# Stick-breaking attention turned round: queries on the partitions, sigmoids and a running product in place of softplus sums

## The chip, the core and the metric

The kernel runs on one core of one Trainium2 chip. The metric is device time in microseconds (us) of one execution. The engines are named as in the profile: PE is TensorE (matmuls; PEld its weight loads), DVE is VectorE, ACT is ScalarE, POOL is GpSimd, SP issues most DMAs. SBUF is the memory in which tiles lie (up to 128 partitions times a free dimension), PSUM the eight banks into which PE writes.

## The reference

One layer over 528 prompt rows (16 learned meta tokens and 512 rows) and 32 sample rows with 1024 cached keys: an input projection, a convolution branch, attention, an output projection, a router, 32 experts, a last norm. What the change touches is this:

```
z = q.k / sqrt(64);  vis = key before query
log_keep = where(vis, log_sigmoid(-z), 0)
later = reverse_cumsum(log_keep) - log_keep
w = where(vis, exp(log_sigmoid(z) + later), 0);   o = w @ v          # 8 heads of 64
b_out = o * rsqrt(mean(o*o over the head) + eps) * g_sb
a_out = silu(layernorm(causal_dwconv(u)))                            # 31 taps, 512 channels
x = x + concat(a_out, b_out) @ w_out
```

So the weight of a key is its own sigmoid times the product of sigmoid(-z) of all keys between it and the query. After that come the router (an RMS norm, 36 logits a row, the choice of 2 of 32 experts) and, for every pair of experts, a gather of rows, two matmuls by weights of 3 MB an expert, and a scatter.

## The kernel before

It is one program with the order of each engine's instructions written out by hand; semaphores join the engines. Its stages, with the lines of the profile:

- **Input projection**, up to 144 us: PE L983. DVE meanwhile runs 94 of the 124 convolution taps (L1857, `tap`): each multiplies 590 columns of `u` by one weight a partition and adds `conv`, both in SBUF.
- **Attention**, 144 to 253 us. Keys are on the partitions, queries in the free dimension. A step is one block of 128 keys, either of a pair of heads against up to 512 queries (16 such, `many`) or of all 8 heads for 32 queries (14 such, `few`: the 32 sample rows against 9 blocks, the last 16 prompt rows against 5). For a step PE makes scores in a PSUM bank (`scores`, L1054, L1073) and masks them (L1057); ACT does Abs, Exp, Ln (`softplus_parts`, L1614 to L1618); DVE joins them (`softplus`, L1935); POOL adds up what earlier blocks gave (L786 to L800); PE subtracts the sums over later keys with a triangular matrix (`reduce_later`, L1092 to L1101); ACT takes Exp (`weights`, L1606); PE multiplies by the values (`weigh`, L1116, L1133). The head norm of a pair needs sums over partitions, so it is another matmul (`head_sums`, L1168) with three ACT and three DVE passes. The 30 taps left are spread over the steps by `TAPS_STEP`. The layernorm's mean and variance lie in the steps: POOL adds the four channel tiles, and PE sums over partitions once for each (L1141, L1150).
- **Output projection and router**, 253 to 347 us. `project(c, ks)` (L1211) adds eight 128-row parts `ks` for chunk `c` of 128 rows: parts 4 to 7 are the attention's, 0 to 3 the convolution's. Each part is two 128x512 matmuls, and a plain f32 matmul is two records in the profile. PE's order is parts 4 to 7 of chunks 0 and 1 and parts 4 and 5 of chunk 2, then `turn_co` (L1185), then the rest of chunks 0, 1, 2 and chunks 3 and 4, with transposes (L1264) and logits (L1281) of rows already done in between.
- **Experts**, 347 to 557 us, 16 pairs; seven slots for weights are loaded ahead of their use, and from slot to slot SP waits for the pair that used it. The first weights are issued after the last attention step (L570), the eighth and later ones after the first gather of rows.
- **End**, 557 to 594 us: both expert rows of a token and the residual are added and normed.

Of the kernel before, what the change touches and what calls it, by code (L numbers as in the profile page):

```python
# [20 lines left out]
P = 128  # L21
# [31 lines left out]
TAPS_STEP = (1, 2, 2, 1, 2, 2, 1, 2, 2, 1, 3, 2, 2, 1, 2, 1, 2, 2, 0, 0, 0, 0, 3)  # L53
MEAN_AT = 26
LAG = 4
# [7 lines left out]
def build(nc, x_prompt, x_sample, cache_k, cache_v, cache_conv, meta, g_mix, w_in, conv_w, conv_b,  # L63
          ln_g, ln_b, g_sb, w_out, g_ffn, w_rg, b_rg, w_re, b_re, w_ei, w_eo, g_fin,
          y_p, y_s, nk_p, nv_p, ncv_p, nk_s, nv_s, ncv_s):
    with ExitStack() as ctx:
# [33 lines left out]
        ntri = negs[:, 0:P]  # L100
        nones = negs[:, P:2 * P]
        identb = sb("identb", [P, P], BF16)
        negb = sb("negb", [P, P], BF16)
# [6 lines left out]
        eps = sb("eps", [P, 1])  # L110
# [30 lines left out]
        qpair = part(21568, 2 * NI * 64).rearrange("p (a i t) -> p a i t", a=2, i=NI)  # L141
# [13 lines left out]
        za = [two(1024 * b) for b in range(2)]  # L155
        el = [two(2048 + 1024 * b) for b in range(3)]
        wt = [two(5120 + 1024 * b) for b in range(3)]
        cs = [two(8192 + 1024 * b) for b in range(2)]
        cs_few = [part(13824 + 256 * b, 256) for b in range(2)]
        osq = [part(19008 + 512 * b, 512) for b in range(2)]  # L160
        orn = [part(20032 + 512 * b, 512) for b in range(2)]
        orn2 = part(21056, 512)
        ot = part(21568, 256)
        otsq = part(21824, 256)
        headsum = part(24192, P)
        ko = [part(lo, 512) for lo in (20032, 20544, 22080, 22592, 23104)]
# [146 lines left out]
        ln_summed = sem("ln_summed")  # L313
# [20 lines left out]
        few_copied = sem("few_copied")
# [68 lines left out]
        N_CONST = 16  # L403
# [6 lines left out]
        few, many = [], []  # L410
        for unit, (q0, p0, blocks) in enumerate([(S0, 32, 9), (512, 0, 5)]):
            for n in range(blocks):
                own = n == 0
                b = blocks - 1 - n
                st = dict(unit=unit, n=HEADS * 32, first=own, last=n == blocks - 1,
                          rows=(p0, p0 + 32) if own else (0, P), q0=q0, p0=p0, b=b, own=own)
                few.append(st)
        for i in range(NI):
            for b in range(3, -1, -1):
                many.append(dict(pair=i, b=b, n=512 - P * b, first=b == 3, last=b == 0, rows=(0, P)))  # L420

        for lst, bufs in ((few, cs_few), (many, cs)):
            for j, st in enumerate(lst):
                st.update(cs=bufs[j % 2], old=bufs[(j - 1) % 2], before=lst[j - 1] if j else None)
        steps, a, b = [], list(few), list(many)
        while a or b:
            steps += [a.pop(0) for _ in range(min(2, len(a)))]
            if b:
                steps.append(b.pop(0))
# [3 lines left out]
        sums = [sum(not st["last"] for st in steps[:s + 1]) for s in range(NS)]  # L433

        order = list(steps)
        order.insert(MEAN_AT, dict(ln="mean"))
        NQ = len(order)
        for q, st in enumerate(order):
            st["q"], st["bank"] = q, (2, 4, 6)[(NQ - 1 - q) % 3]
        few_end = few[-1]["q"]  # L440
        pair_end = [many[4 * i + 3]["q"] for i in range(NI)]

        NORM_AT = (few_end + 6, few_end + 9, few_end + 13)
        assert all(NORM_AT[i] >= pair_end[i] + 4 for i in range(3)) and NORM_AT[2] == NQ + 1
        SUM_BANK = (1, 1, 1, 0)

        CK_AT = {0: 2, 1: 3, 3: 4, 4: 5, 6: 6, 7: 7}
        CK_BANK = (0, 1, 3, 7, 3, 7, 3, 7)
        for q, n in CK_AT.items():
            assert all(p["q"] > q + 1 for p in few if p["unit"] == 0 and not p["own"] and p["b"] == 7 - n)  # L450


        KO_AT = {0: 10, 1: 13, 2: 13, 3: 19, 4: 21}
        KO_BANK = (3, 7, 3, 3, 7)
        KO_COPIED = {0: 9, 1: 12, 2: 13, 3: 18, 4: 19}
        for c in range(NC):
            assert all(st["bank"] + 1 != KO_BANK[c] or "pair" not in st
                       for st in order[8:KO_AT[c]] if "s" in st)

        def step_at(q):  # L460
            return order[q] if 0 <= q < NQ and "s" in order[q] else None

        def scored(st):
            if "pair" in st:
                return ps[:, st["bank"]:st["bank"] + 2, 0:st["n"]]
            return ps[st["rows"][0]:st["rows"][1], st["bank"], 0:st["n"]]

        def of_step(t, st):
            if "pair" in st:
                return t[:, :, 0:st["n"]]  # L470
            return t[st["rows"][0]:st["rows"][1], 0, 0:st["n"]]
# [1871 lines left out]
```

## Time and profile before

| | us |
|---|---|
| runs of the kernel before | 595.35, 593.17, 595.15 (median 595.15) |
| span of the profiled execution, first to last instruction | 594.1 |
| median of the runs over that span: what lies around it | about 1.05 |
| PE busy / DVE / ACT / POOL | 542.8 / 289.6 / 166.8 / 105.8 |
| granted TensorE clock, mean | 0.972 |
| DMA moved | 148.93 MB |

The profiled execution's own time is its span with that 1.05 us around it, about 595.15 us. PE is busy for 91% of the span, but its stages have different limits, so busy shares over the whole span say little; the rows below are taken by stage. Matmul times overlap (they are pipelined), so the time of a row of PE is best read from the chain of waits, where rows follow one another.

### The profile page before, as it was taken

The numbers are of one execution on the slowest core, as the hardware profiler recorded it, in microseconds if no ns is written. First come the engines' busy times: TensorE is split into PE (matmuls) and PEld (weight loads), VectorE is DVE, ScalarE is ACT, GpSimd is POOL, SyncE is SP. The second block draws the span as 40 slices with busy tenths as digits, with TensorE's granted clock in tenths as the row PEclk, the third lists the DMA queues.
The fourth block names the chain that finished last, engine by engine and source line by source line (L and its number), as shares of the span: only waits on it lengthen the run. The fifth ranks groups of instructions, "written<-read, shape, count | busy, mean of one in ns | idle before, by whom it ended". The sixth has DMA issues, their size and how long they took to land.

```text
span 594.1 us, 7819 instructions
## 1 busy us (share of the span) xinstructions
PE 542.8 (91%) x3097; PEld 330.3 (56%) x3098; DVE 289.6 (49%) x500; ACT 166.8 (28%) x280; POOL 105.8 (18%) x134
## 2 busy tenths in 40 slices
PE   6999999999999999799999799999999878888994
PEld 5779999998766644344554663444443323333331
DVE  2862999998868557362464852111112110011147
ACT  4513123222766776462210201111111111101113
POOL 3100000313431342300101121112112111011003
PEclk9999999999999999799999689999999999889998
DMA  8804745302403600049752879999999999999995
GB/s 294 223 2 148 239 145 172 114 1 57 165 19 89 255 0 1 0 117 421 278 213 88 302 265 400 424 423 424 424 425 417 428 423 422 417 423 421 412 365 171
DMA packets 44763, 148.93 MB, mean 251 GB/s; under 512 B 7124, under 2 KB 23532, under 8 KB 36279
## 3 DMA queue, kind: packets, MB, share of 16 engines
q1 hardware_dynamic: 40263, 139.63, 61.0%
q0 software_dynamic: 4464, 8.80, 3.9%
q8 instruction: 25, 0.41, 0.3%
q14 instruction: 11, 0.09, 0.0%
HBM read 136.29 MB, written 19.59 MB: 262 GB/s over the span
## 4 chain that ended last, share of the span: by engine, by line
PE 62%; DMA 19%; DVE 7%; ACT 4%; SPq 3%; issue 3%; POOL 2%; DVEq 0%; POOLq 0%; ACTq 0%
PE ps L983 17%; DMA big<-in_w_expert_out 12%; PE ps L1211 9%; PE ps L1398 8%; PE ps L1423 5%; DMA cw<-h_dram,low 4%; PE ps L948 3%; PE ps L1095 2%; SPq L642 2%; PE ps L1092 2%; PE ps L1379 2%; DMA y_dram<-cw,low 1%; DVE big L1935 1%; PE ps L1054 1%; PE ps L936 1%
## 5 line engine op out<-in xcount | busy, mean ns | idle before, releaser
L1857 DVE SCALAR_TENSOR_TENSOR big<-low,cwt,big 128x590 f32<-128x590 f32 x120 | 94.2, 841 | 0.4
L2233 DVE TENSOR_TENSOR low<-low,ps 128x256 f32<-128x256 f32 x16 | 6.7, 422 | 172.3 <-ACT low L1706 172.3
L1398 PE MATMUL ps<-big,low 128*64 128x512 f32 x320 | 85.0, 593 | 3.5 <-issue 2.3
L983 PE MATMUL ps<-cw_r 128*128 128x280 f32 x256 | 72.3, 292 | 0.0
L983 PE MATMUL ps<-low_r,cw_r 128*128 128x280 f32 x256 | 72.2, 292 | 0.0
L983 PE MATMUL ps<-cw_r,big_r 128*128 128x280 f32 x256 | 72.1, 291 | 0.0
L1423 PE MATMUL ps<-big,low 128*64 128x512 f32 x160 | 47.0, 630 | 11.7 <-DMA big<-in_w_expert_out 4.8
L1211 PE MATMUL ps<-cw,low 128*128 128x512 f32 x128 | 56.5, 594 | 0.0
L1398 PEld LDWEIGHTS ps<-big,low 128*64 128x64 f32 x320 | 29.8, 137 | 45.7 <-issue 45.7
L983 PEld LDWEIGHTS ps<-cw_r 128*128 128x128 f32 x256 | 47.2, 188 | 0.4 <-issue 0.4
L983 PEld LDWEIGHTS ps<-cw_r,big_r 128*128 128x128 f32 x256 | 47.3, 188 | 0.0
L983 PEld LDWEIGHTS ps<-low_r,cw_r 128*128 128x128 f32 x256 | 47.2, 188 | 0.0
L1717 ACT ACTIVATE cw<-ps,low 128x1024 f32<-128x1024 f32 x16 | 17.8, 1115 | 98.1 <-PE ps L1423 98.1
L1398 PE MATMUL ps<-low 128*64 128x512 f32 x128 | 42.3, 593 | 0.2 <-issue 0.2
L1211 PEld LDWEIGHTS ps<-cw,low 128*128 128x128 f32 x128 | 23.9, 190 | 28.2 <-issue 28.1
L1706 ACT ACTIVATE low<-ps 128x256 f32<-128x256 f32 x16 | 6.2, 384 | 108.3 <-PE ps L1398 108.3
L836 POOL DMA_INDIRECT cw<-h_dram,low x16 | 16.5, 1033 | 94.5 <-PE ps L1379 82.9
L848 POOL DMA_INDIRECT y_dram<-cw,low x15 | 15.2, 1012 | 101.0 <-ACT cw L1717 101.0
L1423 PEld LDWEIGHTS ps<-big,low 128*64 128x64 f32 x160 | 14.9, 144 | 31.6 <-issue 31.6
L1935 DVE SCALAR_TENSOR_TENSOR big<-ps,big 128x256 f32<-128x256 f32 (+4 forms) x30 | 19.0, 633 | 27.4 <-ACT big L1618 27.4
L1398 PE MATMUL ps<-cw,low 128*64 128x512 f32 x64 | 28.2, 593 | 1.9 <-issue 1.9
L728 POOL TENSOR_TENSOR stat<-stat,nhalf 128x1 f32<-128x1 f32 (+1 forms) x15 | 15.0, 1005 | 83.1 <-DVE stat L2078 35.4
(285 smaller groups left out, 849.1 us busy)
## 6 DMA issues: line engine op xcount, KB each, us to landing
big<-in_w_expert_in SPq DMA_DIRECT2D x16, 2048.0 KB, 19.8
big<-in_w_expert_out SPq DMA_DIRECT2D x20, 1024.0 KB, 24.3
big<-in_w_in SPq DMA_DIRECT2D x20, 512.0 KB, 5.7
low<-in_w_expert_out SPq DMA_DIRECT2D x8, 1024.0 KB, 30.9
low<-in_w_expert_in SPq DMA_DIRECT2D x4, 2048.0 KB, 23.1
cw<-in_w_expert_in SPq DMA_DIRECT2D x4, 2048.0 KB, 26.8
low<-in_w_expert_in SPq DMA_DIRECT2D x4, 1536.0 KB
big<-in_w_expert_in SPq DMA_DIRECT2D x6, 1024.0 KB, 32.2
```

The costliest lines, as they stand in the source:

```text
L642: sp.dma_start(wi[e % WI_SLOTS][:, ks], w_ei[0, e].rearrange("(p k) n -> p k n", p=P)[:, ks]).then_inc(landed, 16)
L728: pool.tensor_tensor(t, t, nhalf[0:t.shape[0], :].broadcast_to(list(t.shape)), ALU.pow).then_inc(rstd_ready, 1)
L836: pool.indirect_dma_start(out=xg_of(g), out_offset=None, in_=h2_dram, in_offset=bass.IndirectOffsetOnAxis(ap=rows_of[:, g, 0:1].bitcast(U3 ...
L848: pool.indirect_dma_start(out=y_dram, out_offset=bass.IndirectOffsetOnAxis(ap=rows_of[:, g, 1:2].bitcast(U32), axis=0), in_=yg[b], in_offs ...
L948: mm = pe.matmul(ps[:, 4 + c % 2, :], h[:, k, cols], wts[:, k, :], start=m == 0 and k == 0, stop=m == 2 and k == KD - 1, skip_group_check= ...
L983: return pe.matmul(ps[:, proj_bank(j) + half, 0:PROJ], w[:, k, :], h[:, k, cols], start=first, stop=last, skip_group_check=True)
L1211: mm = pe.matmul(ps[0:w, OUT_BANK[c] + n, :], mixt[:, k, P * c:P * c + w], wout[:, k, 512 * n:512 * n + 512], start=k == LATE[0], stop=k = ...
L1398: mm = pe.matmul(ps[TILE * half:TILE * half + TILE, gu_bank(g), :], xt[:, k, TILE * half:TILE * half + TILE], wi_at(2 * g + half, k), star ...
L1423: mm = pe.matmul(ps[TILE * half:TILE * half + TILE, 4 + m, :], gact_t[:, k, TILE * half:TILE * half + TILE], wo[(2 * g + half) % WO_SLOTS] ...
L1717: act.activation((yg_end if g == PAIRS - 1 else yg[b]).rearrange("p (m n) -> p m n", m=2), ps[:, 4:6, :], ACT.Copy, scale=tab[:, g, 2:3]). ...
L1857: ins = dve.scalar_tensor_tensor(conv[:, i, :], u[:, i, j:j + CW], cwt[:, i, j:j + 1], conv[:, i, :], ALU.mult, ALU.add)
L1935: dve.scalar_tensor_tensor(of_step(el[s % 3], st), scored(st), 0.0, of_step(za[s % 2], st), ALU.max, ALU.add).then_inc(el_ready, 1)
```

## The change

**Queries go on the partitions.** A step is now a pair of heads for one block of 128 queries against all its keys at once: 128, 256, 384 or 512 keys (16 steps), or all heads of the 32-row units against 512 keys (3 steps) and against their own 32 keys (2 steps). 21 steps replace 30, in one list `order` of 24 places with three places for transposes of the new keys (`ko`). In a step ACT takes sigmoid(-z) (`keeps`) and sigmoid(z) (`betas`) from PSUM; DVE makes the running product over the keys backwards, one `tensor_tensor_scan` for each head (`running_products`), with both inputs the same SBUF tile; POOL multiplies the two (`weights`); PE turns the weights with 128x128 transposes into PSUM (`turn_weights`), ACT copies them out (`copy_weights`), and PE multiplies by the values with 64 columns a matmul (`weigh`). The triangular matmuls, the Abs, Exp and Ln and POOL's sums are gone.

**The head norm is made in rows**: ACT copies and squares (`outputs`), DVE reduces over the 64 columns of each head, POOL takes the power -0.5, DVE scales, PE turns the result and DVE writes it with its gain to `mixt`. **Layernorm** moves behind the attention: PE sums all four channel tiles (8 matmuls for the mean, 8 for the variance, where 2 and 2 stood), and ACT makes the squares. **Projection**: all four attention parts of chunks 0, 1 and 2 stand ahead of the layernorm (24 matmuls), where 20 stood. **Taps**: one for each place, the last 6 behind the loop. The load of the fourth expert's first matrix waits for `mixb_ready`.

```diff
-TAPS_STEP = (1, 2, 2, 1, 2, 2, 1, 2, 2, 1, 3, 2, 2, 1, 2, 1, 2, 2, 0, 0, 0, 0, 3)
-MEAN_AT = 26
-LAG = 4
+TAPS_STEP = (1,) * 30
+TURN_LAG, SUM_LAG, OUT_LAG = 3, 4, 5
+MEANS_LAG, ROOT_LAG, NORM_LAG, IN_LAG = 6, 7, 8, 9
...
+        groups = [many(0), few(1, 512, 0, 512) + few(0, S0, 32, PAST), many(1), many(2), many(3)]
+        order = groups[0] + [dict(ko=0)] + groups[1] + [dict(ko=1)] + groups[2] + [dict(ko=2)] + groups[3] + groups[4]
...
+            def weights(st):
+                s, lo, n = st["s"], st["lo"], st["n"]
+                w = wts[s % 4][:, :, 0:n]
+                pool.wait_ge(beta_ready, s + 1)
+                pool.wait_ge(left_ready, 2 * s + 2)
+                pool.tensor_tensor(w, w, st["left"][:, :, lo + 1:lo + n + 1], ALU.mult).then_inc(w_ready, 1)
...
+            def keeps(st):
...
+                act.activation(keep[s % 3][:, :, 0:n], ps[:, st["bank"]:st["bank"] + 2, 0:n], ACT.Sigmoid, scale=-1.0).then_inc(keep_ready, 1)
+            def betas(st):
...
+                act.activation(wts[s % 4][:, :, 0:n], ps[:, st["bank"]:st["bank"] + 2, 0:n], ACT.Sigmoid).then_inc(beta_ready, 1)
...
+            def running_products(st):
...
+                for a in range(2):
+                    k = keep[s % 3][:, a, 0:n][:, ::-1]
+                    start = t[:, a, lo + n:lo + n + 1] if "few" in st and not st["own"] else 1.0
+                    dve.tensor_tensor_scan(t[:, a, lo:lo + n][:, ::-1], k, k, start, ALU.mult, ALU.min).then_inc(left_ready, 1)
...
+            for q in range(NQ + IN_LAG):
+                if group_at(q - NORM_LAG) is not None:
+                    heads_normed(group_at(q - NORM_LAG))
+                if step_at(q):
+                    running_products(step_at(q))
+                if group_at(q - MEANS_LAG) is not None:
+                    head_means(group_at(q - MEANS_LAG))
+                if group_at(q - IN_LAG) is not None:
+                    outputs_in(group_at(q - IN_LAG))
+                for _ in range(TAPS_STEP[q] if q < len(TAPS_STEP) else 0):
+                    tap(NI)
...
+            for q in range(NQ + SUM_LAG):
+                if q < NQ:
+                    if step_at(q):
+                        scores(step_at(q))
+                    else:
+                        turn_ko(order[q])
...
+                if step_at(q - TURN_LAG):
+                    turn_weights(step_at(q - TURN_LAG))
+                if step_at(q - SUM_LAG):
+                    weigh(step_at(q - SUM_LAG))
+                if group_at(q - IN_LAG) is not None:
+                    turn_out(group_at(q - IN_LAG))
+                if q == NQ:
...
+                    project(0, LATE[0:4])
+            for g in range(len(groups)):
+                if group_end[g] + IN_LAG >= NQ + SUM_LAG:
+                    if g == len(groups) - 1:
+                        pe.wait_ge(wtt_ready, NS)
+                        project(1, LATE[0:4])
+                    turn_out(g)
+            pe.wait_ge(mixb_ready, NC)
+            project(2, LATE[0:4])
+            mean()
+            variance()
...
             project(0, LATE[4:])
             project(1, LATE[4:])
             turn_h2(0)
-            project(2, LATE[2:], (0,))
+            project(2, LATE[4:], (0,))
```

DVE, the last stretch of the attention before: joins of softplus (L1935, one input in PSUM), layernorm (L1907) and head norms (L1977 to L1979).

```order
L1935 SCALAR_TENSOR_TENSOR big<-ps,big 128x2x128
L1940 COPY low<-ps 128x512
L1935 SCALAR_TENSOR_TENSOR big<-ps,big 128x2x256
L1947 TENSOR_TENSOR big<-low 128x512
L1907 TENSOR_TENSOR low<-big 128x576 x2
L1935 SCALAR_TENSOR_TENSOR big<-ps,big 128x2x384
L1907 TENSOR_TENSOR low<-big 128x576 x2
L1935 SCALAR_TENSOR_TENSOR big<-ps,big 128x1024
```

DVE at the same place now, the four steps of 512 keys. L1855 is the scan (the listing names it so), L1782 a tap, L1861 and L1862 the head means, L1869 the norm, L1881 the write to `mixt`.

```order
L1855 SCALAR_TENSOR_TENSOR big<-big 128x512 x2
L1861 TENSOR_REDUCE stat_h<-big 128x8
L1862 TENSOR_SCALAR stat_h<-stat_h 128x8
L1782 SCALAR_TENSOR_TENSOR big<-low,cwt,big 128x590
L1855 SCALAR_TENSOR_TENSOR big<-big 128x512 x2
L1782 SCALAR_TENSOR_TENSOR big<-low,cwt,big 128x590
L1869 TENSOR_TENSOR big<-big,stat_h 128x512
L1855 SCALAR_TENSOR_TENSOR big<-big 128x512 x2
L1782 SCALAR_TENSOR_TENSOR big<-low,cwt,big 128x590
L1855 SCALAR_TENSOR_TENSOR big<-big 128x512 x2
L1881 TENSOR_TENSOR low<-ps,vt 128x4x128
```

The join that read PSUM has become two scans over SBUF for each step, and a tap, which reads SBUF twice, stands behind each.

POOL in the attention before, from the first step of 384 queries of a pair on (L789 copies a block's own part, L790 and L800 add to earlier sums).

```order
L789 COPY big<-big 128x2x128
L790 TENSOR_TENSOR big<-big 128x2x128
L800 TENSOR_TENSOR big<-big 128x256 x2
L789 COPY big<-big 128x2x128
L790 TENSOR_TENSOR big<-big 128x2x256
L800 TENSOR_TENSOR big<-big 128x256 x2
```

POOL now, all of the loop (L724 the products of `weights`, L703 the roots):

```order
L724 TENSOR_TENSOR big<-big 128x2x128 x4
L724 TENSOR_TENSOR big<-big 128x2x32
L724 TENSOR_TENSOR big<-big 128x1024
L724 TENSOR_TENSOR big<-big 128x2x32
L724 TENSOR_TENSOR big<-big 128x1024 x2
L703 TENSOR_TENSOR stat_h<-stat_h,nhalf 128x8
L724 TENSOR_TENSOR big<-big 128x2x256 x4
L703 TENSOR_TENSOR stat_o<-stat_o,nhalf 128x4
L724 TENSOR_TENSOR big<-big 128x2x384 x4
L724 TENSOR_TENSOR big<-big 128x1024
L703 TENSOR_TENSOR stat_h<-stat_h,nhalf 128x8
L724 TENSOR_TENSOR big<-big 128x1024 x3
```

Small sums and copies have become one wide product for each step.

PE from the end of the attention before (L1116 values, L1168 head sums, L1150 variance, L1211 projection, L1185 `turn_co`):

```order
L1168 MATMUL ps<-big 128x512
L1150 MATMUL ps<-big,negs 128x288 x2
L1211 MATMUL ps<-cw,low 128x512 x4
L1116 MATMUL ps<-big,low 64x512 x2
L1211 MATMUL ps<-cw,low 128x512 x2
L1168 MATMUL ps<-big 128x512
L1211 MATMUL ps<-cw,low 128x512 x14
L1185 MATMUL ps<-ident,low 30x128 x8
L1211 MATMUL ps<-cw,low 128x512 x16
```

PE there now, from the projection of chunk 0 on (L1019 turned weights, L1034 values, L1059 turned outputs, L1120 projection, L1076 and L1085 mean and variance, L1093 `turn_co`):

```order
L1120 MATMUL ps<-cw,low 128x512 x8
L1019 MATMUL ps<-ident,big 128x128 x8
L1034 MATMUL ps<-low,big 128x64 x8
L1019 MATMUL ps<-ident,big 128x128 x8
L1034 MATMUL ps<-low,big 128x64 x16
L1059 MATMUL ps<-ident,big 128x128 x4
L1120 MATMUL ps<-cw,low 128x512 x8
L1059 MATMUL ps<-ident,big 128x128 x4
L1120 MATMUL ps<-cw,low 128x512 x8
L1076 MATMUL ps<-big,negs 128x288 x8
L1085 MATMUL ps<-low,negs 128x288 x8
L1093 MATMUL ps<-ident,low 30x128 x8
```

The variance stood ahead of all projections and stands behind the first 24 of them.

## Rows read from the trace of the kernel before

**Rows 1.** Windows by stage: us, busy (x) by engine, clock, DMA share, GB/s.
```profile
144.00:253.20 109.20, 101.48 (x727) 61.87 (x726) 70.83 (x107) 72.79 (x133) 39.39 (x46) 0.97 0.23 80
253.20:273.40 20.20, 20.20 (x56) 8.87 (x55) 10.77 (x16) 11.66 (x15) 0.00 (x0) 1.00 0.61 215
273.40:326.40 53.00, 53.00 (x197) 26.90 (x196) 26.25 (x71) 7.53 (x11) 6.56 (x15) 1.00 0.60 231
326.40:347.00 20.60, 16.77 (x149) 15.59 (x149) 15.52 (x67) 4.83 (x11) 5.42 (x4) 0.67 0.69 243
347.00:557.00 210.00, 185.82 (x917) 78.41 (x915) 35.28 (x66) 22.48 (x30) 29.09 (x29) 0.98 1.01 418
```

**Rows 2.** Chain that ended last, 253 to 287 us: start, us, what.
```profile
253.35 3.43 PE ps L1211 x8
...
260.56 12.02 PE ps L1211 x28
272.58 0.87 PE ps L1185 x8
273.45 13.74 PE ps L1211 x32
```

**Rows 3.** Longest wait of DVE, 144 to 262 us: total, times, longest.
```profile
DVE big L1935 <- ACT big L1618: 27.4, 20, 4.5
```

**Rows 4.** The same chain, pieces of PE inside the attention.
```profile
152.32 0.45 PE ps L1027 x4
...
198.10 0.84 PE ps L1073 x8
...
203.43 1.06 PE ps L1054 x4
```

**Rows 5.** Groups by form, 144 to 262 us: busy us, mean ns | idle before.
```profile
L1606 ACT ACTIVATE big<-ps 128x1024 f32<-128x1024 f32 x4 | 4.1, 1025 | 15.9 <-PE ps L1095 15.9
...
L1978 DVE SCALAR_TENSOR_TENSOR big<-big 128x512 f32<-128x512 f32 x3 | 2.1, 693 | 0.1
...
L1915 DVE TENSOR_SCALAR big<-ps 128x576 f32<-128x576 f32 x1 | 0.8, 758 | 7.1 <-PE ps L1150 7.1
...
L1636 ACT ACTIVATE big<-big 128x576 f32<-128x576 f32 x1 | 0.7, 683 | 2.6 <-DVE big L1915 2.6
...
L1954 DVE TENSOR_TENSOR big<-big 128x256 f32<-128x256 f32 x1 | 0.4, 431 | 0.0
```

**Rows 6.** Timeline, POOL and DVE alone: start, us, engine, line.
```profile
142.34 3.05 DVE L1857 SCALAR_TENSOR_TENSOR big<-low,cwt,big 128x590 f32<-128x590 f32 x4
...
150.43 0.73 POOL L800 TENSOR_TENSOR big<-big 128x256 f32<-128x256 f32 x1 [1.48 <-DVE big L1935]
...
205.59 1.28 POOL L790 TENSOR_TENSOR big<-big 128x512 f32<-128x512 f32 x1
```

**Rows 7.** Timeline, POOL and DVE beside each other.
```profile
154.75 0.82 DVE L1857 SCALAR_TENSOR_TENSOR big<-low,cwt,big 128x590 f32<-128x590 f32 x1
154.96 1.19 POOL L800 TENSOR_TENSOR big<-big 128x256 f32<-128x256 f32 x1 [1.10 <-DVE big L1935]
...
161.88 0.96 DVE L1857 SCALAR_TENSOR_TENSOR big<-low,cwt,big 128x590 f32<-128x590 f32 x1
162.17 1.25 POOL L800 TENSOR_TENSOR big<-big 128x256 f32<-128x256 f32 x1
```

**Rows 8.** Windows around the fall of the granted clock.
```profile
240.00:244.00 4.00, 1.53 (x7) 0.40 (x6) 1.01 (x2) 3.59 (x4) 3.83 (x3) 0.94 0.00 0
244.00:247.00 3.00, 2.73 (x5) 1.52 (x6) 2.26 (x4) 0.00 (x0) 0.07 (x1) 0.50 0.00 0
...
250.00:253.00 3.00, 3.00 (x11) 1.31 (x11) 0.00 (x0) 1.02 (x1) 0.00 (x0) 0.95 0.00 0
```

**Rows 9.** Chain: the same two groups of matmuls at full and half clock.
```profile
209.25 1.56 PE ps L1092 x4
210.81 1.72 PE ps L1095 x4
...
244.27 2.93 PE ps L1092 x4
247.19 3.33 PE ps L1095 x4
```

More of the change, by code:

```diff
@@ L401, in build, with many, few @@
         lnv_ready = sem("lnv_ready")
-        N_CONST = 16
+        N_CONST = 14
         EARLY_CONST = 9
[L410 to L429, printed above, removed]
+        def many(qb):
+            return [dict(qb=qb, i=i, n=P * qb + P, lo=512 - P * qb - P) for i in range(NI)]
+        def few(unit, q0, p0, keys):
+            sts = [dict(few=unit, q0=q0, p0=p0, own=True, n=32, lo=keys, src=kt, k0=q0)]
+            for k0 in range(keys - 512, -1, -512):
+                sts.append(dict(few=unit, q0=q0, p0=p0, own=False, n=512, lo=k0, src=ckt if unit == 0 else kt, k0=k0))
+            return sts
+        groups = [many(0), few(1, 512, 0, 512) + few(0, S0, 32, PAST), many(1), many(2), many(3)]
+        CHUNK_OF = (0, 4, 1, 2, 3)
+        order = groups[0] + [dict(ko=0)] + groups[1] + [dict(ko=1)] + groups[2] + [dict(ko=2)] + groups[3] + groups[4]
+        NQ = len(order)
+        steps = [st for st in order if "n" in st]
         NS = len(steps)
@@ L432, in build @@
             st["s"] = s
[L433 to L437, printed above, removed]
         for q, st in enumerate(order):
[L439 to L458, printed above, removed]
@@ L460, in step_at @@
-        def step_at(q):
[L461 to L471, printed above, removed]
+            st["q"], st["bank"] = q, 2 * ((NQ - 1 - q) % 2)
@@ new lines, in build @@
+        for g, sts in enumerate(groups):
+            for n, st in enumerate(sts):
+                st.update(g=g, first=n == 0, last=n == len(sts) - 1)
+        whole = [st for st in steps if "qb" in st]
+        for m, st in enumerate(whole):
+            st.update(left=left[m % 3], before=whole[m - 3] if m >= 3 else None)
+        for st in groups[1]:
+            st["left"] = left_few[st["few"]]
+        group_end = [sts[-1]["q"] for sts in groups]
+        O_BANK = (6, 7, 6, 7, 6)
+        def step_at(q):
+            return order[q] if 0 <= q < NQ and "n" in order[q] else None
@@ L803, in _ @@
+            pool.wait_ge(ones_ready, 5)
+            for q in range(NQ + ROOT_LAG):
+                g = group_at(q - ROOT_LAG)
+                if g is not None:
+                    root(stat_o if g == 1 else stat_h)
+                if step_at(q):
+                    weights(step_at(q))
             pool.wait_ge(res_done, 1)
@@ L1137, in mean @@
[L1137 to L1142 removed]
+                    for a in range(2):
+                        mm = pe.matmul(ps[32 * i:32 * i + 32, bank + a, 0:n], qt[64 * a:64 * a + 64, i, q0:q0 + 32],
+                                       st["src"][64 * a:64 * a + 64, i, k0:k0 + n], start=True, stop=True, skip_group_check=True)
@@ L1181, in turn_co @@
+                for i in range(NI):
+                    pe.wait_ge(devsq_ready, i + 1)
+                    for half in range(2):
+                        mm = pe.matmul(ps[:, half, 0:HALF], nones[:, :], lnsq[:, i, HALF * half:HALF * half + HALF],
+                                       start=i == 0, stop=i == NI - 1, skip_group_check=True)
+                mm.then_inc(var_done, 1)
             def turn_co():
-                pe.wait_ge(mixb_ready, NC)
+                pe.wait_ge(lnv_ready, 1)
```

671 lines of the change are left out of this document (264 added, 407 removed).

## The prediction

> **What bounds the kernel.** I read the windows by stage first [rows 1]. From 347 to 557 us the DMAs run at a share of 1.01 and 418 GB/s: the experts' weights bound that stage. Its start hangs on the first gather of rows, which hangs on the router, and the prefetch has slots to spare by then. So whatever moves the end of the router moves the end of the program by as much. Between 253 and 326 us PE is busy throughout, and the chain shows it as one string of projections [rows 2]. The change touches nothing from the rest of chunk 0 on, except that 8 matmuls of chunk 2 remain there where 12 stood. So the question is at what time that string reaches the point that now stands at 273.45 us, and the rest is 4 matmuls shorter: a half chunk is 8 matmuls in 16 records; 8 records take 3.43 us [rows 2], so a matmul is 0.857 us and four are 3.4 us saved.
>
> In the attention (144 to 253 us) PE is busy for 101.5 of 109.2 us and is the bound, with DVE waiting 27.4 us for ACT's three passes [rows 1, 3].
>
> **What PE and ACT do in the new loop.** Prices [rows 4]: two scores of 512 columns 1.06 us (128, 256, 384: 0.42, 0.63, 0.84, in proportion), a 128x128 transpose 0.11 (four in 0.45), a matmul of 64 columns 0.21 (four, eight records, in 0.84), masks 0.22. A step of 512 keys is then 1.06 + 0.22 + 8 x 0.11 + 8 x 0.21 = 3.85 us, of 384 keys 3.0, of 256 2.1, of 128 1.3. The 16 whole steps make 41 us. The 32-row steps have no like in the rows: eight scores of 32 columns by 512, which lie side by side in the array if they can; between 0.86 (all that fit) and 6.9 us (one after another), I take 1.7. With transposes and values 4.3 us each, 13 in all; own steps 3, turned keys and outputs 7. That is 64 us, of which 54 fall inside the 24 places and 10 behind them. ACT does three passes a step; 1024 columns cost 1.02 [rows 5], 3.1 us at 512 keys, about 50 us in the loop with copies. Both are well under the 109 us of before, and alone they would be a large gain.
>
> **What DVE does.** No row shows a scan. From below it costs what a two-input operation costs: 0.43 us for 256 and 0.69 for 512 columns [rows 5], that is 0.17 + 1.02 ns a column. From above I take POOL's add of 512 columns slowed by DVE, 1.25 us for 256 [rows 7] against 0.73 alone, which scaled to 512 is 1.8. Each column of a scan needs the product of the one before it, so I take twice the price of a column: 1.22, 0.96, 0.70, 0.43 and 0.24 us for 512, 384, 256, 128 and 32 columns, nearer to the DVE row than to POOL's end by 0.05. Sum: 8 x (1.22 + 0.96 + 0.70 + 0.43) + 6 x 1.22 + 4 x 0.24 = 34.8 us (20.9 at the lower end, 51 at the upper). Taps: four in 3.05 us [rows 6], 0.76 each, 24 in the loop, 18.3. Head norms in the loop 2.0, head means, cache copies and writes 4.7. DVE alone: 60 us. The Trainium skill says (DVE: opcode table, instruction layouts, handler registers and perf-mode slots; 6. Datapath and trigger behaviour) that the scan's built-in program sends its result back a stage and runs at half throughput. No row here shows that; by it a scan would cost about what I took, and the lower end would be ruled out.
>
> **What POOL does, and what it does to DVE.** 256 columns cost 0.73 us and 512 cost 1.28 alone [rows 6], that is 0.18 + 2.15 ns a column; so 768 cost 1.83 and 1024 cost 2.38. The products: 4 x (0.73 + 1.28 + 1.83 + 2.38) + 3 x 2.38 + 2 x 0.32 = 32.7 us. POOL could do that beside DVE's 60. But look at the two side by side [rows 7]: an add of 256 columns that starts at 154.96, while a tap runs until 155.57, ends at 156.15, 0.58 after the tap's end and not 0.73 after its own start. At 162.17 the same: the tap ends at 162.84, the add at 163.42, again 0.58 later. The later one stands still until the other is done. The add at 150.43 ran beside a DVE copy out of PSUM and took its 0.73 [rows 6]. So what excludes POOL is a DVE instruction with both inputs in SBUF. Before, DVE's largest user in the loop was the softplus join, which reads PSUM. Now taps, norms and all the scans read SBUF twice, and POOL reads it for the whole of its 32.7 us.
>
> I take scans to exclude POOL like taps. Then the two engines' work adds up: 34.8 + 18.3 + 2.0 + 32.7 = 87.8 us, less 0.15 for each of 20 POOL products that were issued while blocked (0.73 - 0.58), 84.8. The Trainium skill's rule (SBUF — State Buffer, Who interferes with whom) is that a DVE instruction with two SBUF inputs contends with a GpSimd instruction that reads SBUF, and that the second fully blocks. The rows on taps agree with 0.58 us both times; whether it holds for a scan no row shows. By it the loop is the sum, without it the larger of the two.
>
> **The sum.** Attention can start at 144.0. The first scan stands behind 16 transposes and two copies on DVE: 144.0 + 2 x 0.6 + 1.8 + 1.4 = 148.5 us. The last scan ends at 148.5 + 84.8 = 233.3. PE (54 us) and ACT (50) have slack there. Behind the last scan, in PE's order: write of group 2's outputs by DVE 0.8 (the values of the first 512-key step wait for it), values 1.7, chunk 0 half 6.9, three more values and two turns 6.9, turned output 0.45, chunk 1 half 6.9, turned output and write 1.25, chunk 2 half 6.9, mean 8 matmuls of 288 columns at 0.48, 3.85. That is 35.6. Then PE has nothing: four subtractions on DVE (0.75 each [rows 5]), 3.0. Variance 3.85. Then nothing but `turn_co` until the first silu: variance to SBUF 0.76, three ACT passes 2.1 [rows 5], two refining passes 1.5, one product 0.75, silu 0.85, with semaphores 6.1. In all 48.6. Before, this chain had the projections as cover; these are now ahead of it.
>
> Two idle stretches of 3 and 6 us have one more price. At 240 to 244 us PE was busy 1.53 of 4 us, and the next 6 us ran at a granted clock of 0.50, 1.2 GHz instead of 2.4 [rows 8]; the same two groups of matmuls took 6.26 us instead of 3.28 [rows 9]. One such fall is 3.0 us, and I take one.
>
> So the rest of chunk 0 starts at 233.3 + 48.6 + 3.0 = 284.9 instead of 273.45: 11.45 later, less 3.4 for the four matmuls, is 8.0 us. Span 594.1 + 8.0 = 602.1; with the 1.05 us around the span, 603.2 against the median of 595.15. All cases below carry the 1.05. Break-even is a loop of 77 us: at less it is a gain.
>
> **Costed at nothing.** Fewer constants and the missing act table ahead of attention: hidden under PE's projections to 144 us. The table loads (two, 1.3 us each) before squares and silu fall into ACT's waits. Weight loads of the experts start with the last attention step, some us earlier or later; the prefetch is done before the gather either way, and the third load's new wait for the last head norm is 9 us with 60 us to spare.
>
> **Rivals.**
> 1. *Scans at the lower end, POOL still excluded.* 20.9 + 18.3 + 2.0 + 32.7 - 3 = 70.9 us: 13.9 less, span 588.2, time 589.2. For it: other DVE operations of one pass cost this. Against it: the product depends on its predecessor.
> 2. *No exclusion for scans* (this is the faster side). Loop by DVE alone, 60 us and 3 of waits for roots and stale outputs: 21.8 less, span 580.3, time 581.4. If only taps exclude POOL, each tap waits for half a product or so, 0.5 x 24 = 12 us more, 593. For it: a scan might read one port's worth at its slow pace. Against it: the rows of taps, and the two inputs are both SBUF.
> 3. *PE falls to 1.2 GHz in the loop.* It is busy 54 of 85 us there, 64%, where the attention before had 93% and lost the clock at its only long gap [rows 1, 8]. At half clock PE's 54 us are 108, it becomes the bound, the loop ends at 252 and the time is 622. Held only in part, because a PE that is the bound is busy: 603 to 622.
> 4. *Scans dearer than I took.* At 1.57 us for 512 the loop is 10 us longer, 613.
>
> **Chances.** Forecast 0.48, its own range 597 to 611. Rival 1 0.17, rival 2 0.18 (0.13 without any exclusion), rival 3 0.10, rival 4 0.07. I predict 603 us. The range of 586 to 616 leaves out most of rival 2 and the far end of rival 3. A measurement here tells 0.5%, 3 us, from no change. Faster by more: rivals 1 and 2, less what ends near 593, 0.31. Same 0.08. Slower 0.61: the forecast and rivals 3 and 4.
>
> **What would show it.** Scans of 512 columns at 1.2 us; POOL's 1024-column products with means well over 2.4 us and DVE's taps well over 0.76; the two engines' busy times in the loop adding up to more than the loop; last scan near 233 us; PE idle by turns in the loop; then two gaps of PE around the variance and a stretch at clock 0.50; the experts' stage unchanged in length. It is wrong if a product and a scan overlap at full pace, if a scan costs 0.7 us, or if PE, not the pair, sets the pace of the loop.

## The result, and the profile after

| | us |
|---|---|
| kernel before, beside it | 594.16 median of 4 runs (592.76 to 595.35) |
| changed kernel | 611.68 median of 4 runs (611.22 to 612.33) |
| ratio | 1.0296, 95% interval 1.0259 to 1.0334 |
| span of the profiled execution | 610.6 (before 594.1) |
| granted TensorE clock, mean | 0.933 (before 0.972) |

The change makes the kernel 3.0% slower: 17.5 us. I had forecast 603 us, slower by 8, and 586 to 616 as the range. Direction and range hold. The span grows by 16.5 us; my sum had 8.0 of them, and 8.5 do not stand in it. The stages of the changed kernel (columns as in [rows 1]):

```profile
144.00:189.40 45.40, 37.93 (x496) 26.02 (x494) 37.98 (x48) 24.08 (x47) 18.73 (x14) 0.77 0.33 116
189.40:213.00 23.60, 12.52 (x52) 8.84 (x50) 14.01 (x19) 7.52 (x12) 8.43 (x6) 0.60 0.40 144
213.00:236.50 23.50, 16.51 (x120) 12.43 (x118) 23.47 (x19) 15.04 (x18) 12.52 (x6) 0.94 0.00 1
236.50:291.40 54.90, 45.33 (x176) 28.87 (x176) 20.84 (x35) 11.31 (x15) 6.30 (x3) 0.87 0.38 147
291.40:308.00 16.60, 16.59 (x35) 7.40 (x36) 7.17 (x14) 4.66 (x6) 2.54 (x12) 0.85 0.40 148
...
365.00:575.00 210.00, 184.47 (x888) 77.36 (x889) 34.29 (x66) 22.48 (x30) 29.60 (x30) 0.99 1.01 420
```

The last line answers to the last of [rows 1]: the experts' stage is the same at the same DMA share, only later. The rest of chunk 0, at 273.45 us in [rows 2], starts at 291.41, 17.96 later; from there to the end it is 319.2 us against 320.65. So all of the loss is made before that point, in two pieces: the loop, from the first scan at 147.55 to the end of the last at 236.50 (88.95 us), and the tail up to 291.41 (54.9 us).

Where VectorE stands still inside the loop (timeline of the changed kernel; in brackets the idle time before the row and what ended it):

```profile
152.72 1.29 DVE L1894 COPY cw<-ps 128x512 f32<-128x512 f32 x2 [3.72 <-PE ps L962]
...
201.16 0.96 DVE L1855 TENSOR_TENSOR_SCAN big<-big 128x384 f32<-128x384 f32 x1 [7.06 <-ACT big L1508]
```

The first is a wait for the turned cache keys at the start. The second names ScalarE's sigmoid, but the chain of waits of the changed kernel (start, us, what) shows what ScalarE itself was behind:

```profile
184.11 0.39 SPq L541
184.50 0.04 issue
184.55 0.58 SPq L529
185.13 0.04 issue
185.17 14.11 DMA out<-low
...
199.36 0.04 ACT low L1533
```

SP issues the load of `w_out` (L541, 4 MB) and only behind it the stores of `ko[1]` (L529, 256 KB each). They land together with the load, 14.11 us later. ScalarE's copy of `ko[2]` (L1533) waits for `ko_stored` 16*4, which counts these stores too, and everything that ScalarE does for the next steps is queued behind that copy. The waits of the changed kernel, 180 to 213 us (total, times, longest):

```profile
ACT low L1533 <- DMA out<-low: 12.9, 1, 12.9
...
PE ps L1019 <- ACT big L1523: 11.1, 1, 11.1
DVE big L1855 <- ACT big L1508: 9.6, 3, 7.1
```

VectorE's last tap ends at 194.10 us and GpSimd's root at 194.97; from then until ScalarE's copy at 199.36 no engine works. TensorE is idle from 189.5 to 200.56 us, and when it starts again its granted clock is 0.50, which is 1.2 GHz. It stays there for the next 12 us (windows, columns as above; the windows from 205 to 209 and from 209 to 213 us show 0.50 too):

```profile
192.00:201.00 9.00, 0.44 (x2) 0.47 (x3) 2.06 (x4) 1.64 (x3) 2.87 (x2) 0.61 0.71 246
201.00:205.00 4.00, 4.00 (x19) 2.81 (x18) 3.84 (x4) 1.30 (x3) 1.89 (x1) 0.50 0.09 23
```

The exclusion that I forecast is in the trace too. VectorE and GpSimd (L724 is the product of the weights) in the changed kernel, in order of time:

```profile
220.76 0.65 DVE L1861 TENSOR_REDUCE stat_h<-big 128x8 f32<-128x512 f32 x1
220.98 2.00 POOL L724 TENSOR_TENSOR big<-big 128x1024 f32<-128x1024 f32 x1 [2.34 <-DVE big L1855]
221.44 1.56 DVE L1862 TENSOR_SCALAR stat_h<-stat_h 128x8 f32<-128x8 f32 x1
...
223.66 2.33 DVE L1855 TENSOR_TENSOR_SCAN big<-big 128x512 f32<-128x512 f32 x2
225.91 0.80 DVE L1782 SCALAR_TENSOR_TENSOR big<-low,cwt,big 128x590 f32<-128x590 f32 x1
226.14 2.79 POOL L724 TENSOR_TENSOR big<-big 128x1024 f32<-128x1024 f32 x1 [0.90 <-DVE big L1855]
226.64 2.83 DVE L1869 TENSOR_TENSOR big<-big,stat_h 128x512 f32<-128x512 f32 x1
```

Two scans without a product beside them take 2.33 us (1.17 each; I took 1.22). A product that starts beside a running tap stands still until the tap is done (2.79 instead of 2.00), and the head norm behind it takes 2.83 us instead of 0.69. Even eight columns (L1862) take 1.56 us beside a product.

The tail, in the chain of waits of the changed kernel:

```profile
236.50 0.59 DVE low L1881
...
237.23 3.64 PE ps L1034 x16
240.87 9.10 PE ps L1120 x16
...
250.84 1.73 PE ps L1034 x16
...
257.42 6.87 PE ps L1120 x16
...
272.64 3.90 PE ps L1076 x16
...
279.38 5.77 PE ps L1085 x16
...
291.41 16.43 PE ps L1120 x32
```

L1034 x16 are the values of a step of 512 keys: 3.64 us at half clock, 1.73 at full. L1120 x16 is one half chunk: 6.87 us at full clock, 9.10 when it begins at half. The variance (L1085) takes 5.77 where the mean, of the same shape, takes 3.90, and the rest of chunk 0 takes 16.43 where it took 13.74 [rows 2]. I had counted one fall of the clock; from the tail on there are three (granted clock 0.50 from 237 to 244 us, 0.54 from 279 to 282, 0.50 from 291 to 294).

### The profile page after: what moved, and what is told of

The parts are those of the page before. It is cut to its first block, busy times and chain, and to the rows that moved or that the text cites. A ratio compares the mean times of both kernels' runs of the same rounds, so it can differ in the third digit from the quotient of the medians.

```text
span 610.6 us, 7803 instructions
## 1 busy us (share of the span) xinstructions
PE 529.4 (87%) x3155; PEld 332.7 (54%) x3156; DVE 306.6 (50%) x496; ACT 143.3 (23%) x228; POOL 100.8 (17%) x110
## 4 chain that ended last, share of the span: by engine, by line
PE 46%; DMA 19%; DVE 15%; issue 13%; SPq 4%; ACT 2%; POOL 1%; DVEq 0%; POOLq 0%; ACTq 0%
DMA big<-in_w_expert_out 12%; PE ps L1120 10%; PE ps L1300 9%; PE ps L1325 5%; DVE big L1855 4%; PE ps L914 4%; DVE big L1782 4%; PE ps L879 3%; DMA cw<-h_dram,low 2%; SPq L619 2%; DMA out<-low 2%; PE ps L1034 2%; PE ps L1281 2%; DMA y_dram<-cw,low 1%; PE ps L867 1%
## 5 line engine op out<-in xcount | busy, mean ns | idle before, releaser
L1782 DVE SCALAR_TENSOR_TENSOR big<-low,cwt,big 128x590 f32<-128x590 f32 x120 | 96.3, 852 | 0.3
L1300 PE MATMUL ps<-big,low 128*64 128x512 f32 x320 | 85.0, 593 | 5.0 <-issue 4.0
L1120 PE MATMUL ps<-cw,low 128*128 128x512 f32 x128 | 61.3, 635 | 5.2 <-ACT low L1581 4.4
L1300 PEld LDWEIGHTS ps<-big,low 128*64 128x64 f32 x320 | 29.8, 137 | 47.3 <-issue 47.2
L1325 PE MATMUL ps<-big,low 128*64 128x512 f32 x160 | 43.8, 597 | 11.9 <-DMA big<-in_w_expert_out 5.3
L1855 DVE TENSOR_TENSOR_SCAN big<-big 128x512 f32<-128x512 f32 (+4 forms) x42 | 42.6, 1054 | 10.7 <-ACT big L1508 10.7
L1120 PEld LDWEIGHTS ps<-cw,low 128*128 128x128 f32 x128 | 25.5, 205 | 35.4 <-issue 28.6
L724 POOL TENSOR_TENSOR big<-big 128x1024 f32<-128x1024 f32 (+4 forms) x21 | 35.7, 1701 | 43.9 <-DVE big L1855 41.4
L767 POOL DMA_INDIRECT cw<-h_dram,low x16 | 16.5, 1033 | 95.4 <-PE ps L1281 83.8
L1034 PE MATMUL ps<-low,big 128*128 128x64 f32 x160 | 25.5, 321 | 6.7 <-DVE low L1881 6.2
L1019 PE MATMUL ps<-ident,big 128*128 128x128 f32 x104 | 17.7, 310 | 14.7 <-ACT big L1523 11.1
```

The costliest lines, as they stand in the source:

```text
L724: pool.tensor_tensor(w, w, st["left"][:, :, lo + 1:lo + n + 1], ALU.mult).then_inc(w_ready, 1)
L767: pool.indirect_dma_start(out=xg_of(g), out_offset=None, in_=h2_dram, in_offset=bass.IndirectOffsetOnAxis(ap=rows_of[:, g, 0:1].bitcast(U3 ...
L1019: mm = pe.transpose(ps[:, 4 + a, P * b:P * b + P], w[:, a, P * b:P * b + P], ident[:, :])
L1034: mm = pe.matmul(ps[:, O_BANK[g], 64 * h:64 * h + 64], w[:, a, P * b:P * b + P], v[:, b, 64 * h:64 * h + 64], start=h == 0 and b == 0, sto ...
L1120: mm = pe.matmul(ps[0:w, OUT_BANK[c] + n, :], mixt[:, k, P * c:P * c + w], wout[:, k, 512 * n:512 * n + 512], start=k == LATE[0], stop=k = ...
L1300: mm = pe.matmul(ps[TILE * half:TILE * half + TILE, gu_bank(g), :], xt[:, k, TILE * half:TILE * half + TILE], wi_at(2 * g + half, k), star ...
```

## The experiments

Each is an edit of the changed kernel. What every profiled execution gives:

| kernel | loop: first scan to end of last | last scan ends | rest of chunk 0 starts, takes | span | median, us |
|---|---|---|---|---|---|
| changed | 88.95 | 236.50 | 291.41, 16.4 | 610.6 | 611.68 |
| start_order | 85.85 | 234.63 | 289.94, 16.6 | 610.0 | 611.05 |
| dve_product | 84.07 | 232.60 | 286.00, 16.6 | 605.3 | 607.47 |
| own_sem | 78.82 | 227.13 | 282.39, 16.5 | 602.3 | 604.15 |
| ko_first | 78.53 | 227.41 | 279.63, 16.7 | 598.4 | 601.94 |
| ko_dve | 73.85 | 222.38 | 275.77, 16.6 | 595.2 | 600.48 |
| cover | 79.13 | 227.06 | 270.68, 13.9 | 588.0 | 589.47 |
| all_four | 73.85 | 222.11 | 265.83, 13.9 | 583.1 | 585.79 |
| in_first | 74.45 | 222.15 | 262.67, 13.9 | 580.4 | 582.92 |
| late_taps | 67.77 | 216.21 | 256.61, 13.9 | 573.2 | 575.57 |

From the start of the rest of chunk 0 to the end it is 316.6 to 320.1 us in all of them. The kernel before, run beside them, had medians of 593.3, 594.03, 592.9 and (own_sem) 594.32. As these differ by up to 1.4 us, a difference of two medians is good to about 1 us only, and the ratios to the kernel before are the safer measure. The starts in the table are those of the timeline; in the chain of waits, rows that follow another without a gap begin 0.1 to 0.2 us later.

### The stores ahead of the load

```diff
 store_kos(0)
+store_kos(1)
 sp.wait_ge(av_done, groups[1][-1]["s"] + 1)
 sp.dma_start(wout, ...).then_inc(wout_loaded, 16)
-store_kos(1)
 store_kos(2)
```

> Changed kernel with one pair of statements exchanged on SP: the stores of ko[1] are issued ahead of the 4 MB load of w_out instead of behind it. Theory A (stores queued behind a load): in the changed kernel the stores took 14.11 us behind the load, ScalarE waited 12.86 us for ko_stored before it could copy ko[2], and VectorE then idled 7.06 us; that idle goes, with part of the TensorE time at half clock behind it: 611.7 less 7 to 10, 601.5 to 605. Theory B (VectorE's share of work is not the bound there, some other wait takes the place): less than 3 us saved, 609 to 612.

Measured: 601.94 us (600.21 to 602.89), ratio to the kernel before 1.0146, interval 1.0104 to 1.0189. 9.7 us are saved (8.9 by the two ratios), the upper end of theory A; B falls. The loop is 10.4 us shorter, more than the 7.06 of VectorE's idle time: the short waits behind it (1.83 and 0.66 us, TensorE's scores at half clock) go as well, and the wait at the start is 1.2 us shorter in this execution. In the same 9 us VectorE is now never idle and the clock stays up (window of ko_first):

```profile
192.00:201.00 9.00, 7.14 (x50) 4.45 (x48) 9.00 (x10) 6.38 (x10) 5.38 (x4) 1.00 0.54 213
```

With that one line exchanged the kernel takes about what I had forecast for the change, 603 us. But it gets there with a loop of 78.5 us where my sum had 84.8, a tail of 52.2 where it had 51.6, and 1.5 us more than my sum behind it.

Which of the two is at fault, the place in the queue or the wait? `ko[2]` lies in the buffer of `ko[0]` (L166), whose stores were issued at 157.09 us. It needs those two alone. So the order was left and the wait cut to what it needs:

```diff
-... t).then_inc(ko_stored, 16)
+... t).then_inc(ko0_stored if c < 2 else ko_stored, 16)
...                                          # copy of ko[2]
-act.wait_ge(ko_stored, 16 * 4)
+act.wait_ge(ko0_stored, 16 * 2)
...                                          # layernorm's squares: still all six stores
-act.wait_ge(ko_stored, 16 * 6)
+act.wait_ge(ko0_stored, 16 * 2)
+act.wait_ge(ko_stored, 16 * 4)
```

> Changed kernel with the stores of ko[0] counted on a semaphore of their own, and the copy of ko[2], which lies in the buffer of ko[0], waiting for these two alone instead of for all four; the load of w_out stays ahead of the stores of ko[1]. Theory A (the copy waits for stores that it doesn't need: those of ko[0] landed some 25 us earlier, those of ko[1] come with the load): ScalarE's wait of 12.9 us goes, and the time is that of the run with the stores ahead of the load, 600 to 604. Theory B (the load itself holds something else up at 185 to 199 us, for instance the buffer or the queue): the stall stays in part, 606 to 611.

Measured: 604.15 us (602.57 to 604.24), ratio to before 1.0155, interval 1.0110 to 1.0200. Theory A, 0.15 us above its range; by the ratios it is 0.5 us from ko_first, and the loop takes 78.8 us against 78.5. The stores are as slow as ever, but no engine's waits name them any more (DMA issues of own_sem, 180 to 215 us: count, KB each, us to landing):

```profile
cw<-in_w_out SPq DMA_DIRECT2D x1, 4096.0 KB, 14.1
out<-low SPq DMA_DIRECT2D x2, 256.0 KB, 13.8
```

So the stall needs both: stores behind a load, and a count that cannot tell whose stores have landed.

### The start

```diff
-pool.wait_ge(ck_turned, 4)                 # ahead of the first product
-pool.memset(left_few[1][...], 1.0)
...
 weights(step_at(q))
+if q == 1: wait and memset here
...
-copy_ck(3) ahead of the scans of step 1     # VectorE
+copy_ck(3) behind them
```

> Changed kernel with two waits for the turned cache keys moved behind the first steps: GpSimd sets the ones of left_few[1] behind the second product instead of ahead of the first, and VectorE copies the fourth pair of cache blocks behind the scans of step 1 instead of ahead of them. Theory A (the loop is a chain that starts there): VectorE's idle 3.72 us at 149 goes, 2 to 4 us saved, 607.7 to 609.7. Theory B (the loop's later waits take it back): within 1 us of 611.7.

Measured: 611.05 us (609.88 to 611.80), ratio to before 1.0288, interval 1.0244 to 1.0332. The wait is smaller (3.72 to 1.39 us) and the loop 3.1 us shorter, but this execution's first scan came 1.2 us later than that of the changed kernel, and the median differs by 0.6. A holds for the loop alone: the time misses its range and lies in B's, and a gain in time is not shown.

### The product left out, and the product on VectorE

```diff
-pool.tensor_tensor(w, w, left[:, :, lo+1 : lo+n+1], ALU.mult)
+pool.tensor_tensor(w[:, :, 0:1], w[:, :, 0:1], left[:, :, lo+1 : lo+2], ALU.mult)   # no_product, ko_noprod
+dve: wait beta_ready, left_ready; dve.tensor_tensor(w, w, left[...], ALU.mult)       # dve_product, ko_dve
```

> Changed kernel with GpSimd's product of the weights cut to one column of each step (the rest of the product is left out, so the weights are not the reference's). GpSimd's 35.7 us of products in the loop fall to under 5. Theory A (scans and taps on VectorE and products on GpSimd exclude each other, the loop is their sum): the loop of 89 us loses 20 to 28 us until TensorE with its 54 us or the waits bound it, 584 to 592. Theory B (they run side by side; the loop is bound by waits between the engines): only the latency of the product goes, 3 to 6 us, 606 to 609.

Measured: the whole takes 856.57 us, and that number says nothing here: behind the attention this kernel works on other numbers, and between 606 and 803 us it runs matmuls for further tiles of the experts (L1343 and L1349, 48 and 96 of them) that the changed kernel never runs. The theories' totals can't be judged; the loop can. It is 75.5 us with VectorE idle 11.65 us at 194.67, the wait for the stores again, which hides part of the gain. So the same edit with the stores first:

> Changed kernel with the stores of ko[1] ahead of the load of w_out, and GpSimd's product cut to one column (the rest of the product is left out, so what follows the attention works on other numbers and only the loop is read, first scan to last scan). With the stores ahead and the whole product the loop took 78.5 us. Theory A (scans, taps and products exclude each other): the loop falls to 60 to 66 us, and TensorE's transposes and scores set part of it. Theory B (side by side): 74 us or more.

Measured (one execution, 843.55 us, not read for the same reason): the loop is 58.88 us against 78.53. Windows of the two loops, first ko_first, then ko_noprod:

```profile
148.88:227.41 78.53, 55.03 (x636) 38.57 (x634) 74.67 (x81) 44.91 (x71) 39.72 (x24) 0.93 0.27 101
```

```profile
148.47:207.35 58.88, 51.96 (x636) 37.80 (x634) 53.73 (x81) 43.86 (x71) 17.69 (x24) 0.94 0.37 135
```

VectorE executes the same 81 instructions in 53.73 us instead of 74.67. That is 20.9 us of standing still, in instructions that the profile counts as busy, and the loop gives back 19.7. Theory A holds (the loop even ends 1.1 us below its range), B falls. The groups by form say the same. First ko_first, then ko_noprod, both from 147 to 240 us, so that the groups of L1862 also hold one or two behind the loop; inside the loops it has two of 128x8, of 1.73 us each and of 0.17:

```profile
L1855 DVE TENSOR_TENSOR_SCAN big<-big 128x512 f32<-128x512 f32 x14 | 22.0, 1610 | 0.5 <-ACT big L1508 0.5
...
L1862 DVE TENSOR_SCALAR stat_h<-stat_h 128x8 f32<-128x8 f32 x3 | 3.6, 1210 | 0.1
```

```profile
L1855 DVE TENSOR_TENSOR_SCAN big<-big 128x512 f32<-128x512 f32 x14 | 16.7, 1234 | 0.4 <-ACT big L1508 0.4
...
L1862 DVE TENSOR_SCALAR stat_h<-stat_h 128x8 f32<-128x8 f32 x4 | 0.7, 172 | 0.1
```

> Changed kernel with the product of the weights moved from GpSimd to VectorE, right behind the step's two scans. Theory A (exclusion): GpSimd's 35.7 us of products become about 16 us of VectorE (15,200 columns, estimated at 1.05 to 1.1 ns each from VectorE's products of 1024 columns), nothing excludes VectorE any more, and the loop is shorter by 14 to 18 us: 594 to 598. Theory B (no exclusion, VectorE is already the busiest engine of the loop): its 16 us are added to VectorE, 5 to 16 us slower than the changed kernel, 617 to 628.

Measured: 607.47 us (607.11 to 608.57), ratio to before 1.0240, interval 1.0197 to 1.0283. 4.2 us faster than the changed kernel (3.3 by the ratios): the direction of A at about a quarter of its size, and B is wrong in sign. The scans fall to 1.23 us each, as without a product; but the products now cost VectorE 1.23, 0.96, 0.69 and 0.43 us for 1024 to 256 columns (17.4 us in all, 16.2 of them in the loop; there are 13,440 columns, not the 15,200 that I had counted), and what they did to it from GpSimd was about 20 us and not 30. 20.9 less 16.2 is 4.7, and the loop is 4.9 us shorter. I put the missing rest down to the wait for the stores, and tried that with both edits and the start:

> Changed kernel with the stores of ko[1] ahead of the load of w_out, the product of the weights on VectorE, and the two start waits moved. Theory A (in the run with the product on VectorE alone the wait for the stores at 192 to 199 gave back what the steps ahead of it had gained): the loop is 71 to 73 us instead of 78.5, and the time 595 to 598. Theory B (VectorE's own work is the bound, GpSimd's product cost nothing): 600 to 604, as with the stores alone.

Measured: 600.48 us (596.98 to 601.17), ratio 1.0105, interval 1.0077 to 1.0133. The loop is 73.85 us, 0.85 above A's range, and the median lies in B's. Against ko_first the loop is 4.7 us and the rest of chunk 0 3.9 us earlier, the median 1.5 (2.4 by the ratios); the profiled execution is one of the quicker ones. So the idea that the wait for the stores had swallowed the gain is wrong: 10.4 us (stores), 4.9 (product) and 3.1 (start) add up to 18.4, and together they give 15.1. From these figures and the 3.3 to 4.2 us above I estimate the product on VectorE alone at 2 to 4 us.

### The layernorm under the projections

```diff
 project(0, LATE[0:4])
+mean()
...
 turn_out(3); project(1, LATE[0:4]); turn_out(4)
+variance()
 project(2, LATE[0:4])
-mean()
-variance()
...
+deviation(0..3) ahead of outputs_in(3)     # VectorE; the last six taps 2, 2, 2
```

> Changed kernel with the stores of ko[1] ahead of the load of w_out (601.9 us alone), and the layernorm's matmuls between the early halves of the output projection: the mean behind the half of chunk 0, the deviations on VectorE ahead of the last but one outputs_in, the variance between the halves of chunks 1 and 2. Theory A (the tail is a chain in which TensorE waits for the layernorm, and its clock falls in those waits): the rest of chunk 0 starts about 13 us earlier (266 to 268 instead of 279.6) and runs at full clock, 13.7 instead of 16.7 us; 586 to 590. Theory B (the transfers of the expert weights set the later stages): at most 5 us of it reach the end, 597 to 602.

Measured: 589.47 us (588.99 to 590.57), ratio to before 0.9922, interval 0.9894 to 0.9951: with the stores first, the changed kernel is faster than the one before. 12.5 us less than ko_first, theory A. Its rest of chunk 0 starts 9.0 us earlier and not 13: I had taken TensorE to be idle where the mean now stands, and it isn't, so the mean's 3.9 us are still on the path. A further 2.8 us are the clock: the chain of waits of cover has no gap from 227.78 us on, and the same 32 records take 13.73 us instead of 16.69:

```profile
240.59 3.88 PE ps L1076 x16
...
251.91 6.87 PE ps L1120 x16
258.78 0.44 PE ps L1059 x4
259.22 3.88 PE ps L1085 x16
263.10 6.87 PE ps L1120 x16
269.97 0.87 PE ps L1093 x8
270.84 13.73 PE ps L1120 x32
```

> The four edits together: stores of ko[1] ahead of w_out, product on VectorE, start waits moved, layernorm between the halves of the output projection. Theory A (each edit shortens its own stretch, and the stretches follow one another): 580 to 584, faster than the kernel before (593.3 beside it). Theory B (the weight transfers set the later stages): 590 or more.

Measured: 585.79 us (584.87 to 587.35), ratio 0.9865, interval 0.9843 to 0.9887. Faster than before, but 1.8 us above A's range, between the two theories. Beside cover, which ran with it, the product and the start give 3.7 us together; how much of the shortfall is the product's share is not shown.

### Two steps further

```diff
 # VectorE, place q                        # in_first
+outputs_in(group)
 running_products(step)
-outputs_in(group)
 # late_taps, besides
-TAPS_STEP = (1,) * 24 + (2, 2, 2)
+TAPS_STEP = (1,) * 14 + (0,) * 10 + (4, 4, 4, 4)
 # and mean() behind turn_out(3)
```

> The four edits together (585.8 us), and VectorE's outputs_in of a group ahead of the scans of its turn instead of behind them. Theory A (TensorE's wait of 4.9 to 6.2 us for mixb, between the last turned weights and the first weighing of the last group, is made by the two scans and the product that stand ahead of outputs_in on VectorE): TensorE resumes about 3.5 us earlier, and as it is busy without a gap from there on, 582 to 583.5. Theory B (the half of chunk 0, which waits for nothing else, then waits for the weights of the last steps instead): within 1 us of 585.8.

Measured: 582.92 us (582.15 to 583.52), ratio 0.9821, interval 0.9793 to 0.9849. Theory A: the half of chunk 0 starts at 223.49 instead of 227.63, and the rest 3.2 us earlier.

> As in_first, with ten more of the 30 convolution taps behind the last scans (14 in the loop, 16 behind it) and the mean's matmuls behind the last weighing and turn_out(3), so that the taps have until then. Theory A (VectorE bounds the loop: 70.1 us busy in 73.9, TensorE has 54.0): the loop loses ten taps of 0.82 us, 8 us, until TensorE and ScalarE bound it, and the taps lie beside the half of chunk 0: 576 to 580. Theory B (in the tail VectorE becomes late for the mean, and TensorE idles): no more than 2 us below in_first.

Measured: 575.57 us (574.98 to 576.60), ratio to before 0.9702, interval 0.9674 to 0.9731, so 2.7 to 3.3% faster than the kernel before. Theory A, 0.4 us below its range. For ten taps the loop is 6.7 us shorter than that of in_first (74.45 us in the table) and 6.1 shorter than that of all_four (windows of all_four, then of late_taps):

```profile
148.26:222.11 73.85, 54.93 (x636) 39.16 (x634) 70.12 (x100) 44.93 (x71) 5.94 (x4) 0.89 0.29 107
```

```profile
148.44:216.21 67.77, 53.38 (x653) 38.85 (x652) 64.04 (x92) 44.70 (x71) 6.35 (x4) 0.97 0.31 117
```

VectorE still bounds it (64.04 us busy of 67.77), and not TensorE and ScalarE as I had expected. Ten is a little too many: TensorE waits 1.55 us for the last tap before the mean.

## Why the forecast was right in direction and half in size

- **Direction and mechanism of the loop: right.** VectorE and GpSimd set its pace together. PE's busy 63.98 us and ACT's 44.71 in the loop were my 54 and 50, PE dearer by its time at half clock.
- **Scans: right.** 32.6 us undisturbed against 34.8; my rivals 1 and 4 are out. That a product makes scans stand still is shown by 1.61 against 1.23 us a scan of 512 columns. The Trainium skill's rule (SBUF — State Buffer, Who interferes with whom) holds for the scan as it did for the taps, and rival 2 is out.
- **The mis-sized term: "32.7 us of products", 29.7 in the sum.** A product of 1024 columns takes 2.00 us alone, not 2.38: I drew a line through 256 and 512 columns, and the 512 row was another line's add. Then only the part that VectorE waits for counts: where the product waits for a tap, VectorE loses nothing. The two runs give about 20 us (at least, since ko_noprod's small products still stand in the way a little).
- **The step that failed: "Costed at nothing".** I counted VectorE's work in the loop and let nothing else stop it: 84.8 us. It was busy for 73.6 us, blocked time included, and idle for 15.3: 7.06 behind the stores, 3.72 at the start, 3.6 for scores at half clock, 0.8 for a root. The change added a wait: the kernel before has five tiles for the turned keys, the new one two pairs, and `ko[2]` shares the first, behind a wait for all four stores so far. I did not ask what was queued on SP ahead of the last two. In the kernel before the same load stood ahead of stores of `ko` as well, and none of its engines waited for them in the attention. It is the largest item that my sum left out: the stores alone are worth 9.7 us (8.9 by the ratios), as much as the whole of what my sum missed. That the total still lay near is in part luck, as the errors had opposite signs. Scans, taps and norms had 55.1 us in my sum, and all of VectorE's 81 instructions take 53.7 undisturbed (the 4.7 us of its other work in my list were not in the 84.8); the products had 29.7 and cost 19.9 (73.64 less 53.73); the idle time had nothing and took 15.3. Together that is 4.1 us too little.
- **The tail: right but for the clock.** 48.6 us without it, 54.9 measured, of which 4.1 (first values and half of chunk 0) and 1.9 (variance) are half clock: 48.9 without. I had taken one fall at 3.0 us; they cost 6.0 there and 2.7 in the rest of chunk 0. Rival 3 was right on the fall in the loop (0.77 and 0.60 in the windows) and wrong on its price: TensorE has slack there even at 1.2 GHz, except for the 3.6 us above.
- **Rest of chunk 0 to the end:** four matmuls less, 3.4, and 2.7 back by the clock make 0.7 us gained; 1.5 measured.

Sum of the difference: loop +4.15 against my sum, tail +3.3 (54.9 against 51.6), first scan 0.95 earlier, clock in the rest +2.7, less 0.7 elsewhere: 8.5 us of span above my 602.1.

## What to carry to other kernels

When a change adds a wait for a store, walk the issuing queue backwards from every store that the semaphore counts: here a load of 4 MB ahead of two 256 KB stores made a wait of 12.9 us, and all that was queued behind the waiting instruction was late with it; a semaphore for each buffer avoided it. When two engines exclude each other, the cost is what the busier one stands still, seen by running the same instructions without the other; moving the work over was worth only the difference. A chain that is made of short handovers between engines wants matmuls with no dependence on it laid between. In cover they paid twice: they filled the gaps, and the matmuls behind them ran at full clock.

## What I had not expected of the hardware

- A `tensor_scalar` on 128x8 took 1.56 us beside a product of GpSimd and 0.17 without one. I had expected that only instructions with two SBUF tensors stand still.
- GpSimd's power (-0.5) of 128x8 held up nothing on VectorE, though it reads and writes SBUF (spans on GpSimd are rough): in the changed kernel it ran from 223.08 for 2.15 us, and two scans beside it, from 223.66, took their 2.33 us. By the Trainium skill's rule named above (SBUF — State Buffer, Who interferes with whom) the second to start would block; this row does not agree with it, nor do two taps beside the power at 178.56, 1.56 us for both. Why is open. Its price also grows with the columns: 1.53 us for 128x4, 2.15 for 128x8.
- Two stores of 256 KB behind a load of 4 MB in the same queue took 14.0 us to land (median), the load itself 13.9: they ended together, and did not pass it. Issued ahead of the load they took 2.9 us (ko_first).
